# A decoder trunk with experts: twelve weight tile buffers instead of eight, and four operations moved

**Profiler page.** How to read it: one execution, slowest core, us unless ns; L and a number is a source line. 1 busy time by engine, 2 the same in 40 slices (tenths; PEclk the granted TensorE clock), 3 DMA queues, 4 the chain that set the end, 5 groups by cost and what they waited for, 6 DMA issues and landing times.

```text
span 2239.1 us, 28815 instructions
## 1 busy us (share of the span) xinstructions
PE 2209.1 (99%) x10226; PEld 1818.8 (81%) x10226; DVE 1565.5 (70%) x1732; ACT 1240.5 (55%) x1524; POOL 375.8 (17%) x179
## 2 busy tenths in 40 slices
PE   9999999999999999999999999999999999999997
PEld 7887888888888888888888887888878888888875
DVE  5557677666565566555564557586679999999998
ACT  5445454454444444444445445454457788877885
POOL 2121212222222222222221121112210000000000
PEclk9999999999999999999999999999999999999999
DMA  8454554555555555555555454455599999999996
GB/s 307 156 195 151 170 201 152 194 183 187 194 183 186 206 188 190 184 205 185 192 188 170 151 201 151 169 191 181 188 328 360 367 369 366 363 380 364 364 361 228
DMA packets 258159, 517.64 MB, mean 231 GB/s; under 512 B 9444, under 2 KB 13684, under 8 KB 256628
## 3 DMA queue, kind: packets, MB, share of 16 engines
q1 hardware_dynamic: 254624, 504.61, 64.7%
q0 software_dynamic: 3312, 11.90, 1.8%
q10 hardware_dynamic: 144, 0.05, 0.0%
HBM read 510.91 MB, written 13.65 MB: 234 GB/s over the span
## 4 chain that ended last, share of the span: by engine, by line
PE 81%; DVE 8%; issue 4%; ACT 3%; DMA 3%; DVEq 0%; ACTq 0%; POOL 0%; SPq 0%; POOLq 0%
PE acc L1610 21%; PE acc L1612 21%; PE acc L1611 21%; PE acc L1889 4%; PE acc L1891 4%; PE acc L1890 4%; DVE w_lo L1019 3%; DMA scr<-tokens_dram,slot_token 2%; ACT w_hi L665 2%; PE X L1870 1%; PE X L1714 1%; PE X L1729 1%; DVE nat L1171 1%; PE X L1638 0%; DVE eg L1514 0%
## 5 line engine op out<-in xcount | busy, mean ns | idle before, releaser
L665 ACT ACTIVATE w_hi<-raw 128x1024 fp32r<-128x1024 f32 x744 | 779.1, 1059 | 616.8 <-PE acc L1612 565.7
L1019 DVE TENSOR_TENSOR w_lo<-raw,w_hi 128x1024 fp32r<-128x1024 f32 x606 | 772.0, 1293 | 468.3 <-ACT w_hi L665 465.9
L1610 PE MATMUL acc<-w_hi,a_hi 128*128 128x512 f32 x1632 | 643.5, 394 | 3.0 <-DVE w_lo L1019 2.9
L1612 PE MATMUL acc<-w_hi,a_lo 128*128 128x512 f32 x1632 | 636.3, 390 | 0.0
L1611 PE MATMUL acc<-w_lo,a_hi 128*128 128x512 f32 x1632 | 635.6, 389 | 0.0
L594 POOL TENSOR_TENSOR w_lo<-raw,w_hi 128x1024 fp32r<-128x1024 f32 x138 | 342.9, 2485 | 1276.9 <-ACT w_hi L665 1024.8
L1610 PEld LDWEIGHTS acc<-w_hi,a_hi 128*128 128x128 f32 x1632 | 306.7, 188 | 66.9 <-issue 3.6
L1612 PEld LDWEIGHTS acc<-w_hi,a_lo 128*128 128x128 f32 x1632 | 306.4, 188 | 65.0
L1611 PEld LDWEIGHTS acc<-w_lo,a_hi 128*128 128x128 f32 x1632 | 306.8, 188 | 61.8
L1889 PE MATMUL acc<-w_hi,a_hi 128*128 128x512 f32 x752 | 301.7, 401 | 4.1 <-DVE w_lo L1019 4.0
L1891 PE MATMUL acc<-w_hi,a_lo 128*128 128x512 f32 x752 | 293.7, 391 | 0.0
(11 more groups left out here) (227 smaller groups left out, 1451.0 us busy)
## 6 DMA issues: line engine op xcount, KB each, us to landing
raw<-in_w_in SPq DMA_DIRECT2D x111, 1024.0 KB, 4.9
raw<-in_moe_w_gate SPq DMA_DIRECT2D x64, 1024.0 KB, 12.9
more_raw<-in_moe_w_up SPq DMA_DIRECT2D x64, 1024.0 KB, 13.0
raw<-in_dense_w_gate SPq DMA_DIRECT2D x44, 1024.0 KB, 5.0
raw<-in_dense_w_up SPq DMA_DIRECT2D x44, 1024.0 KB, 5.0
raw<-in_dense_w_down SPq DMA_DIRECT2D x44, 1024.0 KB, 5.1
raw<-in_w_out SPq DMA_DIRECT2D x32, 1024.0 KB, 5.2
raw<-in_moe_w_down SPq DMA_DIRECT2D x32, 1024.0 KB, 12.1
```

Of the source, the lines that this page charges most:

```text
L665: nc.scalar.activation(w_hi[:, slot], raw_tile(tile)[1][:, u % TILE_UNITS], ACT.Copy)\
L1019: nc.vector.tensor_tensor(w_lo[:, slot], raw_tile(u // TILE_UNITS)[1][:, u % TILE_UNITS], w_hi[:, slot].bitcast(F32), ALU.subtract).then_i ...
L1610: nc.tensor.matmul(dst, hi, w_hi[:, slot, c], start=first and c == 0, stop=False)
L1612: ins = nc.tensor.matmul(dst, lo, w_hi[:, slot, c], start=False, stop=last and c == UNIT_CHUNKS - 1)
```

**Timings so far.**

| what | value |
|---|---|
| time, median of 3 runs | 2241.28 us (2241.02 to 2241.69) |
| time of the profiled execution | 2240.86 us |
| span in the profile | 2239.1 us |
| PE (TensorE matmul) busy | 2209.1 us, 99% |
| DVE (VectorE) busy | 1565.5 us, 70% |
| ACT (ScalarE) busy | 1240.5 us, 55% |
| POOL (GpSimd) busy | 375.8 us, 17% |
| bytes moved | 517.64 MB, mean 231 GB/s |

**Task.**

```python
def swiglu(h, wg, wu, wd):
    return (jax.nn.silu(h @ wg) * (h @ wu)) @ wd

def moe_swiglu(h, router_w, wg, wu, wd):
    tokens = h.reshape(b * s, d)
    probs = jax.nn.softmax((tokens @ router_w).astype(jnp.float32), axis=-1)
    top_p, top_i = lax.top_k(probs, TOP_K)
    top_p = top_p / jnp.sum(top_p, axis=-1, keepdims=True)
    gates = jnp.sum(one_hot(top_i, N_EXPERTS) * top_p[..., None], axis=1)
    y = jnp.zeros_like(tokens)
    for e in range(N_EXPERTS):
        y = y + gates[:, e:e + 1] * swiglu(tokens, wg[e], wu[e], wd[e])
    return y.reshape(b, s, d)
```

**Modification.**

- The experts have twelve tile buffers, in a ring: `masks_raw` (over the attention masks), the four of `raw`, two in `h`, the four of `more_raw`, and `qk_raw` (over the turned q and k). The first expert tile goes once into `scr`. Each buffer has its own condition for the first load, and GpSimd clears `scr` for the gathers only after the first tile has been split.
- The first twelve tiles are issued in a mixed order, and gate's second half is loaded a half earlier in each pass. The load of `final_norm` and that of `h` go to the end of the last pass.
- The token of the next pass is found 8 units ahead of the down part (2 before) and read 7 ahead of it (0 before). The gate value is still read where it was.
- The product of the silu (`silu1`) is one unit later. The values of the second pair of stick-breaking heads, and the turn of their output, are one unit later.

```diff
+MORE_SLOTS = 4
+MOE_SLOTS = 12
-... "values": (5, 17), "turn": (9, 21)}
+... "values": (5, 18), "turn": (9, 22)}
-    slots_at, slots_read = DOWN0 - 2, DOWN0
+    slots_at, token_read, slots_read = DOWN0 - 8, DOWN0 - 7, DOWN0
+        first_home = as_tile(scr[:])
+        moe_homes = [(RAW_SLOTS, as_tile(masks_raw[:, 0:TILE_UNITS * UNIT_CHUNKS * COLS]))]
+        moe_homes += [(s, raw[:, s]) for s in range(RAW_SLOTS)]
+        moe_homes += [(RAW_SLOTS + 1 + b, as_tile(h[:, b])) for b in range(BLOCKS)]
+        moe_homes += [(RAW_SLOTS + 3 + s, more_raw[:, s]) for s in range(MORE_SLOTS)]
+        moe_homes += [(RAW_SLOTS + 3 + MORE_SLOTS, as_tile(qk_raw[:]))]
...
+                    if ahead == 0:
+                        sp_.wait_ge(oT_ready, 8 * DEPTH)
+                    elif ahead == 1:
+                        sp_.wait_ge(m_ready, 4 * DEPTH)
+                    elif ahead < H_TILES[0]:
+                        low_ready(sp_, TILE_UNITS * (tile - RAW_SLOTS - 2) + TILE_UNITS - 1)
+                    elif ahead < H_TILES[1]:
+                        sp_.wait_ge(h_out, 16 * NCOL)
+                        sp_.wait_ge(xnT_ps, 4 * (2 * DEPTH - 1))
+                        sp_.wait_ge(rr_ready, 2 * DEPTH)
+                    else:
+                        sp_.wait_ge(used, M0)
...
-                    load_wide(tile, wg[0], slice(0, COLS))
-                    load_wide(tile + CH // GC, wu[0], slice(0, COLS))
-                    tile += MOE_SLOTS
+                    load_wide(tile, wg[0], halves[0])
+                    load(tile + 4, up[0])
+                    load(tile + 5, up[1])
+                    load(tile + 8, next_gate[0])
+                    load(tile + 9, next_gate[1])
+                    load(tile + 6, up[2])
+                    load(tile + 7, up[3])
+                    load(tile + 10, next_gate[2])
+                    load(tile + 11, next_gate[3])
+                    tile += 3 * CH // GC
...
+            low_ready(pool, M0 + TILE_UNITS - 1)
             nc.gpsimd.memset(x_rows[:], 0.0).then_inc(pool_own, 1)
...
-                pool.wait_ge(slot_ready, lin(n + 1, per, i))
+                pool.wait_ge(token_ready, lin(n + 1, per, i))
...
-                if u < DOWN0 and step == 5:
+                if u < DOWN0 and step == 6:
                     dve.wait_ge(dve_own, own.now())
                     nc.vector.tensor_tensor(silu1, accs[:, 2 * half], eg[:, 0], ALU.mult).then_inc(free[0], 1)
...
-                if u == slots_read and not tail:
+                if u == token_read and not tail:
                     dve.wait_ge(rows_out, lin(16 * NCOL, 16, i))
                     nc.vector.tensor_copy(slot_dest[:], slot_token[:]).then_inc(dest_ready, 1)
                     dve.wait_ge(dest_ready, lin(1, 1, i))
-                    read_slots(1, 1, i)
+                    read_token(1, 1, i)
+                if u == slots_read and not tail:
+                    read_slots(i)
```

More of the change, by code:

```diff
@@ L33 @@
 RAW_SLOTS = 4
-MOE_SLOTS = 8
+MORE_SLOTS = 4
+MOE_SLOTS = 12
 SPLIT_SLOTS = 4
@@ L104, in trunk @@
     quad_start = [(1 + max(j for j in range(NJ) if jobs[j][0] == q)) * JOB_UNITS for q in range(4)]
-    SB_STEPS = {"scores": (1, 13), "sums": (2, 14), "weights": (4, 16), "turned": (5, 17), "values": (5, 17), "turn": (9, 21)}
+    SB_STEPS = {"scores": (1, 13), "sums": (2, 14), "weights": (4, 16), "turned": (5, 17), "values": (5, 18), "turn": (9, 22)}
     FOX_STEPS = {"scores": (2, 11), "second": (5, 14), "values": (6, 17), "turn": (9, 20)}
@@ L142, in trunk @@
     NO_TOKEN = 4096
-    assert MAX_PASSES < TABLE and M0 % 8 == 0 and PASS_TILES % MOE_SLOTS == 0
+    assert MAX_PASSES < TABLE and M0 % 8 == 0 and PASS_TILES == 2 * MOE_SLOTS
     groups_before = [0, GROUPS[0]]
@@ L180, in trunk @@
             o_hi, o_lo = (attention.enter_context(nc.sbuf_tensor(name, [P, CH, BLOCKS * P], F32R)) for name in ("o_hi", "o_lo"))
-        more_raw = sb("more_raw", [P, MOE_SLOTS - RAW_SLOTS, TILE_UNITS, UNIT_CHUNKS, COLS])
+        more_raw = sb("more_raw", [P, MORE_SLOTS, TILE_UNITS, UNIT_CHUNKS, COLS])
         scr = sb("scr", [P, 4 * COLS])
@@ L193, in trunk @@
         eg = sb("eg", [P, BLOCKS, COLS])
-        qT = sb("qT", [P, QUAD, BLOCKS * P])
-        kT = sb("kT", [P, QUAD, BLOCKS * P])
+        with ExitStack() as turned:
+            qT, kT = (turned.enter_context(nc.sbuf_tensor(name, [P, QUAD, BLOCKS * P], F32)) for name in ("qT", "kT"))
+        qk_raw = sb("qk_raw", [P, 2 * QUAD * BLOCKS * P])
         ob = sb("ob", [P, 4, P])
@@ L199, in trunk @@
         tri_le = sb("tri_le", [P, P])
-        sb_neg = sb("sb_neg", [P, PW])
-        fx_neg = sb("fx_neg", [P, PW])
-        fx_bias = sb("fx_bias", [P, QUAD, PW])
+        with ExitStack() as masks:
+            sb_neg = masks.enter_context(nc.sbuf_tensor("sb_neg", [P, PW], F32))
+            fx_neg = masks.enter_context(nc.sbuf_tensor("fx_neg", [P, PW], F32))
+            fx_bias = masks.enter_context(nc.sbuf_tensor("fx_bias", [P, QUAD, PW], F32))
+        masks_raw = sb("masks_raw", [P, (QUAD + 2) * PW])
         thin_hi = sb("thin_hi", [P, 3, CH, HEADS], F32R)
@@ L254, in trunk, with as_tile @@
         x_rows = scr
+        def as_tile(t):
+            return t.rearrange("p (u c n) -> p u c n", u=TILE_UNITS, c=UNIT_CHUNKS)
+        first_home = as_tile(scr[:])
[4 more added lines that the diff above has]
+        moe_homes += [(RAW_SLOTS + 3 + MORE_SLOTS, as_tile(qk_raw[:]))]
+        H_TILES, MORE_TILES = (6, 8), (8, 12)
+        assert len(moe_homes) == MOE_SLOTS
         h_gained = raw[:, 0:2].rearrange("p s u c n -> p (s u c n)").rearrange("p (b n) -> p b n", b=BLOCKS)
@@ L270, in trunk @@
         loaded = [sem(f"loaded{s}") for s in range(MOE_SLOTS)]
+        first_home_in = sem("first_home_in")
         hi_ready = sem("hi_ready")
@@ L365, in trunk @@
         slot_ready = sem("slot_ready")
+        token_ready = sem("token_ready")
         hT_ps = sem("hT_ps")
@@ L386, in raw_tile @@
         def raw_tile(tile):
-            s = tile % RAW_SLOTS if tile < M0 // TILE_UNITS else (tile - M0 // TILE_UNITS) % MOE_SLOTS
-            return s, raw[:, s] if s < RAW_SLOTS else more_raw[:, s - RAW_SLOTS]
+            ahead = tile - M0 // TILE_UNITS
+            if ahead < 0:
+                return tile % RAW_SLOTS, raw[:, tile % RAW_SLOTS]
+            if ahead == 0:
+                return None, first_home
+            return moe_homes[(ahead - 1) % MOE_SLOTS]
         def tile_loaded(eng, tile, per=0, i=None):
             s, _ = raw_tile(tile)
-            if tile < M0 // TILE_UNITS:
+            ahead = tile - M0 // TILE_UNITS
+            if ahead == 0:
+                eng.wait_ge(first_home_in, 16)
+            elif ahead < 0:
                 eng.wait_ge(loaded[s], lin(16 * (tile // RAW_SLOTS + 1), 16 * per // (TILE_UNITS * RAW_SLOTS), i))
             else:
-                turn = (tile - M0 // TILE_UNITS) // MOE_SLOTS + 1
+                turn = (ahead - 1) // MOE_SLOTS + 1
                 if s < RAW_SLOTS:
@@ L426, in load @@
                 ahead = tile - M0 // TILE_UNITS
-                if RAW_SLOTS <= ahead < MOE_SLOTS and i is None:
-                    sp_.wait_ge(used, M0)
+                landed = first_home_in if ahead == 0 else loaded[slot]
+                if ahead >= 0 and i is None:
+                    if ahead == 0:
+                        sp_.wait_ge(oT_ready, 8 * DEPTH)
[9 more added lines that the diff above has]
+                        sp_.wait_ge(used, M0)
                 elif i is not None or tile >= RAW_SLOTS:
-                    u = TILE_UNITS * (tile - (RAW_SLOTS if ahead < RAW_SLOTS else MOE_SLOTS)) + TILE_UNITS - 1
-                    low_ready(sp_, u, TILE_UNITS * per, i)
+                    low_ready(sp_, TILE_UNITS * (tile - (RAW_SLOTS if ahead < 0 else MOE_SLOTS)) + TILE_UNITS - 1,
+                              TILE_UNITS * per, i)
                     if i is not None and ahead >= 0:
@@ L436, in load @@
                 sp_.dma_start(to.rearrange("p u c n -> p (u c) n"),
-                              src.rearrange("(c p) n -> p c n", p=P)).then_inc(loaded[slot], 16)
+                              src.rearrange("(c p) n -> p c n", p=P)).then_inc(landed, 16)
             def load_wide(tile, w, col, per=0, i=None):
@@ L522, in _, with finish_pass @@
                     wg, wu, wd = moe_w_gate[0], moe_w_up[0], moe_w_down[0]
-                    load_wide(tile, wg[0], slice(0, COLS))
-                    load_wide(tile + CH // GC, wu[0], slice(0, COLS))
-                    tile += MOE_SLOTS
+                    halves = [slice(n * COLS, (n + 1) * COLS) for n in range(HALVES)]
+                    load_wide(tile, wg[0], halves[0])
+                    up = [wu[0][t * COLS:(t + 1) * COLS, halves[0]] for t in range(CH // GC)]
+                    next_gate = [wg[0][t * COLS:(t + 1) * COLS, halves[1]] for t in range(CH // GC)]
+                    load(tile + 4, up[0])
[7 more added lines that the diff above has]
```

(42 more changed lines are left out.)

**After the run.** Change in run time: -0.53%.

The changed kernel takes 2229.66 us (2229.21 to 2229.91, five runs) against 2241.28 us before: the ratio is 0.9947, with a 95% interval from 0.9935 to 0.9958. That is 11.6 us less.

The account below looks back on a forecast made before the run. The prediction took tensor and vector engine to limit each other in the expert stage; -6.5 (silu product), -2 (token), +2.5 (clear) and zero for the rest made -6 us: 2235 us, likely between 2225 and 2243 us.

Parts of the forecast that it names:

- Later values: Attention: values and turn of second stick-breaking pairs one unit later, four places; put at zero, as no wait was read there.
- Silu product one unit later: Expert stage: lets one split go ahead of the product, about 0.64 us sooner; half of 13.5 us of waits, -6.5 us.
- Sooner token: Expert stage: takes away the 2.2 us in which the turn of the rows waited for the gather; -2 us.
- Late clear: Before the first gather: GpSimd clears `scr` after the first tile's split, token-row writes queue behind it; +2.5 us, once.
- Twelve buffers: Expert stage: nothing waits for weights, so twelve buffers alone should give the steady passes nothing.

**Why the time fell by 11.6 us, and what the prediction had of it.**

The main cause is the later values matmul of the attention. It waited for the turned attention weights, `wT`, in the second stick-breaking quad (group of heads) of both layers; one unit later it finds `wT` ready. With that move alone the kernel took 2234.98 us beside 2242.31 us, and the traces show 2.6 us in the first layer and 4.2 us in the second. The rest, 4.1 us, comes from the experts, and there from the moves and the buffers together: the sooner token and the later silu product shorten a pass from 70.6 to 69.97 us, and the greater stock of tiles lets that last to the end. With all of the change but tiles asked for only eight ahead, the experts gained nothing (621.38 us from matmul 6500 to 8970, before 621.48); with twelve ahead they took 617.25 us.

The prediction was 2235 us, 6 us less than before, within a range that held the time. The direction was right, but the sum was made of terms most of which were wrong, and that the range held the time is in good part luck: the largest term was put several times too high, and two that were put at nothing gave more than all the others.

- **Later values, put at zero: about 7 us.** This is the step that failed most. The prediction's list of waits began at 1590 us, in the experts, and so held nothing of the attention. Of the four places of this move, two had the wait. The list of TensorE's waits over the whole run has this wait at its head (4.7 us in two waits, as long as 2.4 us each).
- **Silu product one unit later, put at 6.5 us: 1 to 2 us.** With the product put back the changed kernel took 2231.63 us beside 2242.31 of the kernel before, and a pass 70.2 instead of 69.97 us. Two errors add up in the forecast. It added the wait on the weight loads (9.5 us) to that on the matmuls (4.0 us), which are the same stalls seen on two rows of one engine: each of the ten waits of matmuls lies within one of weight loads, as 1749.97 to 1750.31 us in 1749.55 to 1750.31. In the steady passes that is one stall a pass and not two, and the matmuls lose 0.34 us by it. And about half of what the earlier split gave went to the later hidden values: on the weight loads the wait for the split is 5.2 us less with the move, and the wait for these 2.5 us more.
- **Sooner token, put at 2 us: 2 to 3.5 us.** With the token put back the changed kernel took 2232.98 us beside 2242.31 of the kernel before, a pass took 70.3 us, and the turn of the rows waited 3.1 us for the gather; in the traces the experts took 3.3 us longer. The direction and the reason were right. The size is given as a span because the changed kernel was not timed on the chip of that run; the same holds for the silu product.
- **Late clear, put at 2.5 us more: nothing.** It is 11.8 us from the first tokens' matmul to the first turn of rows, before and after. GpSimd did wait 5.8 us before the clear, but the last write of the token rows still waited 1.1 us for its rows from the vector engine (4.7 before), and the gather then waited 12.5 us, before and after, for the token, which comes from the vector engine too. So the clear was not on the gather's path; the 7.9 us that the forecast went by were a wait of the sync queue.
- **Twelve buffers, put at nothing: 4.6 us, given the moves.** The prediction read rightly that no engine waited for a tile in the kernel before, and concluded too much. The transfers were nearly at their limit there: if they set the pass, it takes 71.7 us, as the late passes with eight tiles ahead show, while the engines took 70.6 us. The stock of eight tiles was being used up by about 1.1 us a pass and just lasted; the sync queue's wait for a buffer, between 1690 and 1760 us and between 2110 and 2180 us, shows it:

  ```profile
  SPq L435 <- DVE w_lo L1019: 52.8, 24, 3.0
  ...
  SPq L435 <- DVE w_lo L1019: 6.1, 5, 1.6
  ```

  The changed kernel at 69.97 us a pass, with each tile asked for only eight ahead, ran out of stock in the sixth of eight passes and took 2234.24 us; with twelve, beside it, 2229.67 us. An estimate from these numbers: seven passes at 1.73 us (71.7 - 69.97) draw 12 us of stock, about four tiles of 3.0 us (71.7 / 24), as many as the ring gained. A theory formed from the two traces, that the buffers are worth nothing, fell with these runs.

Perfetto Trace Analysis of the Trainium skill says, under Optimization Strategy, that the same gap again and again on the engine that should be busy can mean that there is no room for the next tile, by the number of buffers or the size of tiles. The kernel with eight tiles ahead agrees in part. TensorE's weight loads waited for splits 20 times there, 8.9 us together from 1690 to 2195 us, and 8 times and 3.1 us with twelve. But in its late passes ScalarE waited for tiles (nine short waits for the gate's, three in each pass) while the sync queue waited only 0.6 us for a buffer (2110 to 2180 us): what was late then was the transfer.

Three points of the attribution stay open. The terms were measured by taking one thing out at a time, and they don't add up as they stand, since the buffers pay only when the passes are short. The later values were not taken out of the changed kernel alone. And twelve buffers with none of the moves were not tried.

**What to carry to other kernels.**

Read the list of waits of the engine that bounds the kernel over the whole run before going to one stage, and do not add a wait of weight loads to that of the matmuls behind it before looking whether they are one stall. In a queue that loads ahead, look at how long it still waits for free buffers, from pass to pass. If that wait shrinks, as here from 52.8 to 6.1 us, the transfers are slower than the engines, "nobody waits for data" holds only until the stock is gone, and each further gain of the engines needs more stock or fewer bytes.

**What the runs showed of the hardware.**

The same wait cost different amounts in the two layers. It was 2.35 us of idle matmuls in each. In the first, TensorE was busy 0.66 of the 3 us from 214 us and the clock stayed at 1.00; in the second it was busy 0.71 of the 3 us from 1390 us, and the clock was 0.57 in the next 4 us, with matmuls of 0.63 us for 0.39. The loss was 2.6 us in one and 4.2 us in the other, so the clock's part, by estimate, is about 1.6 us. In the kernel with the later values there was no such fall. TensorE: Matmul & The Clock Gate of the Trainium skill puts it so, under What's actually happening: "the default state is throttled, and activity releases the throttle." The trace agrees for the second layer; why the first was spared, no run here shows.

With eight tiles ahead or twelve, the transfers of 1 MB tiles ran at 364 to 368 GB/s with a busy share of 1.01 to 1.02 from 1830 to 2110 us. A greater depth of loads did not make them faster; it only kept the engines from meeting their pace before the end.
